# Weights of a DMA-fed decoder layer: one tensor of wide rows, or two tensors that take the loads in turn

### What is the reference?

```python
D_MODEL = 2048; SEQ = 512; DEPTH = 1; HEAD_DIM = 64; N_HEADS = 32; N_KV = 4
SWA_WINDOW = 128
D_FF = 256 * math.ceil(8 * D_MODEL / (3 * 256))
def swiglu_ffn(x, w_gate_up, w_down):
    g, u = jnp.split(x @ w_gate_up, 2, axis=-1)
    return (jax.nn.silu(g) * u) @ w_down
...
    y = swa_sink_attention(x, a_w_in[j], a_sinks[j], a_w_out[j])
    x = layer_norm(DEEPNORM_ALPHA * x + y, ln_g[i, 0], ln_b[i, 0])
    x = layer_norm(DEEPNORM_ALPHA * x + swiglu_ffn(x, ffn_w_gate_up[i], ffn_w_down[i]), ln_g[i, 1], ln_b[i, 1])
```

### What does the change do?

The loads are dealt out in turn to two tensors: loads 0, 2, 4, ... lie side by side in `w_even`, loads 1, 3, 5, ... in `w_odd`. The order of the loads, their sizes, their places in the ring and their waits stay as they are. Each tensor is padded so that its row is an odd multiple of 4,096 bytes: 700,416 bytes (171 times) and 684,032 bytes (167 times), where the row of the one tensor was 1,380,352 bytes (337 times).

```diff
--- before.py
+++ after.py
@@ -22,7 +22,10 @@
 MASKED = 1.0e30
 BANK = 512
 
-ROW_GAP = 1024
+ROW_STEP = 1024
+
+
+LANES = 2
 PIECE_COLS = 4 * BANK
 
 
@@ -80,7 +83,11 @@
     return loads
 
 
-def trunk_rows(nc, head_rows, x_halo, ln2_in, w_rows, ff_chunks, out):
+def load_cols(stream, load):
+    return sum(piece.cols for piece in stream[load.first:load.first + load.count])
+
+
+def trunk_rows(nc, head_rows, x_halo, ln2_in, w_even, w_odd, ff_chunks, out):
     T = out.shape[0] // 2
     D = 2 * out.shape[1]
     KD = D // P
@@ -128,7 +135,12 @@
 
     AT = [0]
     for load in LOADS:
-        AT.append(AT[-1] + sum(STREAM[load.first + b].cols for b in range(load.count)))
+        AT.append(AT[-1] + load_cols(STREAM, load))
+    ROW_AT = []
+    lane_end = [0] * LANES
+    for n in range(len(LOADS)):
+        ROW_AT.append(lane_end[n % LANES])
+        lane_end[n % LANES] += AT[n + 1] - AT[n]
 
     def landed_before(n):
 
@@ -137,7 +149,8 @@
 
     def source(n):
 
-        return w_rows[:, AT[n]:AT[n + 1]]
+        lane = (w_even, w_odd)[n % LANES]
+        return lane[:, ROW_AT[n]:ROW_AT[n] + AT[n + 1] - AT[n]]
 
     with ExitStack() as ctx:
         def sb(name, shape, dt=F32, scope=ctx):
@@ -845,8 +858,15 @@
         else:
             name, parts = of_kind[piece.kind]
             rows.append(shared[name][parts * piece.chunk + piece.part])
-    rows.append(np.zeros((P, ROW_GAP), np.float32))
-    shared = {"ln2": shared["ln2"], "w_rows": np.concatenate(rows, axis=1)}
+    lanes = [[], []]
+    for n, load in enumerate(loads_of(stream)):
+        lanes[n % LANES].extend(rows[load.first:load.first + load.count])
+    shared = {"ln2": shared["ln2"]}
+    for name, lane in zip(("w_even", "w_odd"), lanes):
+        steps = -(-sum(part.shape[1] for part in lane) // ROW_STEP) // 2 * 2 + 1
+        gap = steps * ROW_STEP - sum(part.shape[1] for part in lane)
+        lane.append(np.zeros((P, gap), np.float32))
+        shared[name] = np.concatenate(lane, axis=1)
     sinks = np.repeat(np.asarray(inputs["a_sinks"])[0].reshape(-1, 2).T, T, axis=0)
     ln1 = np.stack([np.asarray(inputs[n])[0, 0].reshape(2, KD // 2, P).transpose(2, 1, 0) for n in ("ln_g", "ln_b")],
                    axis=1).reshape(P, 2 * KD)
@@ -865,7 +885,7 @@
         })
 
     nc = bacc.Bacc("TRN2", target_bir_lowering=False, num_devices=1)
-    order = ["head", "x_halo", "ln2", "w_rows"]
+    order = ["head", "x_halo", "ln2", "w_even", "w_odd"]
     args = [nc.dram_tensor(f"in_{n}", maps[0][n].shape, F32, kind="ExternalInput").ap() for n in order]
     result = nc.dram_tensor("out_rows", (2 * T, D // 2), F32, kind="ExternalOutput").ap()
     trunk_rows(nc, *args, ff_chunks, result)
```

### What did one profiled run look like?

How to read it: one execution, slowest core, us unless ns; L and a number is a source line. 1 busy time by engine, 2 the same in 40 slices (tenths; PEclk the granted TensorE clock), 3 DMA queues, 4 the chain that set the end, 5 groups by cost and what they waited for, 6 DMA issues and landing times.

```text
span 533.6 us, 4147 instructions; the slowest of 8 cores (529.6 to 533.6 us)
## 1 busy us (share of the span) xinstructions
PE 425.0 (80%) x1826; PEld 152.9 (29%) x1826; DVE 35.2 (7%) x113; ACT 33.3 (6%) x84; POOL 23.8 (4%) x42
## 2 busy tenths in 40 slices
PE   0999989995867795876978778978668677887886
PEld 0343334532222241311322222313113122232232
DVE  0201142304000000000000000000000000000003
ACT  0000132210010000000000000000000000000011
POOL 3840000000000000000000000000000000000000
PEclk9999999998888898877777867778888888778787
DMA  8999999999999999999999999999999999999993
GB/s 240 332 340 341 343 346 343 341 339 349 341 341 342 343 344 343 350 338 346 341 340 348 339 349 347 341 344 344 346 346 341 346 335 343 348 348 339 337 332 137
DMA packets 11833, 178.66 MB, mean 335 GB/s; under 512 B 1316, under 2 KB 2084, under 8 KB 3112
## 3 DMA queue, kind: packets, MB, share of 16 engines
q1 hardware_dynamic: 11520, 177.14, 96.7%
q10 hardware_dynamic: 296, 1.26, 0.7%
HBM read 177.87 MB, written 0.52 MB: 334 GB/s over the span
## 4 chain that ended last, share of the span: by engine, by line
DMA 88%; PE 11%; issue 0%; ACT 0%; DVE 0%; SPq 0%; ACTq 0%
DMA raw<-in_w_rows 86%; PE ps L594 3%; PE ps L609 2%; DMA y_row<-in_ln 2%; PE ps L599 1%; PE ps L730 1%; PE ps L619 1%; PE ps L631 1%; PE ps L700 0%; PE ps L648 0%; PE ps L702 0%; PE ps L649 0%; PE ps L721 0%; ACT y_row L422 0%; SPq L290 0%
## 5 line engine op out<-in xcount | busy, mean ns | idle before, releaser
L609 PE MATMUL ps<-raw,x1t 128*64 128x512 f32 x704 | 205.4, 738 | 73.6 <-DMA raw<-in_w_rows 73.6
L609 PEld LDWEIGHTS ps<-raw,x1t 128*64 128x64 f32 x704 | 57.2, 163 | 209.7 <-issue 107.9
L619 PE MATMUL ps<-raw,hm 128*64 128x384 f32 (+2 forms) x480 | 90.3, 529 | 11.3 <-DMA raw<-in_w_rows 11.3
L619 PEld LDWEIGHTS ps<-raw,hm 128*64 128x64 f32 x480 | 37.2, 158 | 72.2 <-issue 60.8
L619 PE MATMUL ps<-raw,o_cols 128*64 128x512 f32 x128 | 29.8, 598 | 1.9 <-DMA raw<-in_w_rows 1.9
L609 PE MATMUL ps<-raw,head 128*64 128x512 f32 x128 | 29.4, 599 | 0.0
L535 DVE TENSOR_TENSOR hm<-sg,ps 128x256 f32<-128x256 f32 x11 | 4.6, 422 | 373.4 <-ACT sg L388 373.4
L381 ACT ACTIVATE gu_rows<-ps 128x512 f32<-128x512 f32 x11 | 6.6, 597 | 343.0 <-PE ps L609 343.0
L321 POOL TENSOR_SCALAR bias<-head 64x192 f32<-64x192 f32 x32 | 21.9, 684 | 9.4 <-DMA head<-in_head 6.9
L594 PE MATMUL ps<-raw 128*128 128x512 f32 x32 | 17.1, 685 | 0.0
L730 PE MATMUL ps<-y_row,pick 4*128 4x512 f32 x8 | 7.2, 1072 | 12.5 <-DMA y_row<-in_ln 12.5
(11 more groups left out here) (81 smaller groups left out, 108.9 us busy)
## 6 DMA issues: line engine op xcount, KB each, us to landing
raw<-in_w_rows SPq DMA_DIRECT2D x34, 3072.0 KB, 18.4
raw<-in_w_rows SPq DMA_DIRECT2D x29, 2048.0 KB, 12.2
raw<-in_w_rows SPq DMA_DIRECT2D x4, 1024.0 KB, 10.4
raw<-in_w_rows SPq DMA_DIRECT2D x4, 512.0 KB, 11.4
raw<-in_w_rows SPq DMA_DIRECT2D x2, 768.0 KB, 11.3
raw<-in_x_halo ACTq DMA_DIRECT2D x1, 1024.0 KB, 10.3
head<-in_head SPq DMA_DIRECT2D x1, 632.0 KB, 8.8
raw<-in_w_rows SPq DMA_DIRECT2D x4, 128.0 KB, 10.0
```

What stands on the lines that cost most here:

```text
L609: step = nc.tensor.matmul(ps[half(h), bank, :], lhs(piece.part, b), slot[:, columns(2 * b + h)], start=first, stop=last)
L619: step = nc.tensor.matmul(ps[half(h), bank, 0:width], lhs, slot[:, cols], start=first, stop=last)
```

### How long did it take before?

| | |
|---|---|
| median of 3 runs | 534.47 us (534.14 to 535.48) |
| the profiled execution's own time | 535.41 us |
| its span on the slowest core | 533.6 us |
| spans of the eight cores | 529.6 to 533.6 us |
| granted TensorE clock of the cores | 0.850 to 0.916 |
| busy: PE, DVE, ACT, POOL | 80%, 7%, 6%, 4% of the span |
| HBM read and written by the core | 177.87 MB, 0.52 MB |
| mean rate over the span | 334 GB/s |

### What was predicted before the run?

The prediction took the stream of weights to bound the kernel. It summed about 13 us of fill and first loads, 177 MB at 344 GB/s and about 10 us of end, all unchanged, to 534.3 us, between 528 and 541.

### Did it help?

New time over old: 1.0025, so close to no change.

The change made the kernel slower by a little: 535.68 us, median of 26 runs (534.6 to 537.09), against 534.4 us (533.6 to 535.89) before. The ratio is 1.0025, 95% interval [1.0018, 1.0032], so 1.3 us.

A forecast was written before the change was run, and what follows sets the result against it.

The forecast's parts named there:

- the weight stream bounds the kernel: From 13 to 500 us: DMA share 0.99 or 1.00, 339 to 345 GB/s, TensorE busy 50 to 58 us of 66 or 67.
- nothing is added: Weight loads: no byte or transfer added or removed; order, sizes and waits stay, and the number of packets should too.
- odd multiples of 4 KB: Row steps, old 337 and new 171 and 167 times 4,096 bytes: rows should spread over low address bits alike.
- the rate stays at 344 GB/s: Whole weight stream, roughly 515 us: rate expected unchanged; 1% of rate would be 5 us.
- The same argument: Row addresses: steps that are odd multiples of 4 KB spread rows alike, so the rate stays at 344 GB/s.
- The sum: Whole kernel: fill and first loads about 13 us, 177 MB at 344 GB/s, end about 10 us, all unchanged; 534.3 us.
- 13 us of fill: Start of the kernel: fill and first loads take about 13 us, unchanged.
- 10 us of end: After the last load: the end takes about 10 us, unchanged.
- The strongest way to the other side: Whole stream: two tensors in turn open memory at more places, 344 to 339 GB/s, 542 us; slower given 0.25.
- The spread between stretches: Stretches of the run before: 339 to 345 GB/s, some 1.7%, taken as the size another address pattern may have.

### Why was the prediction wrong?

The prediction was no change, 534.3 us, because nothing but addresses changes and every odd multiple of 4 KB between rows was held to be equally good. The kernel became slower by 0.25% [0.18%, 0.32%], 535.68 us against 534.4 us. The main cause is the distance between the rows of the weights, while the loads take turns between two tensors: with the steps that the change brought, the same packets take a little longer in all. With these steps, 171 and 167 times 4,096 bytes, both set to 173 by padding, and all else as changed, the mean span of the eight cores fell from 1.79 us (± 0.42) to 0.50 us (± 0.40) above the kernel before run beside them, a difference of 1.29 us (± 0.49). With both set to the old 337, in runs whose kernel before took 534.3 to 534.4 us, it fell from 1.16 us (± 0.27) to 0.41 us (± 0.30).

- **That the weight stream bounds the kernel held from 67 us on.** On the slowest core, before and after, the DMA share of the stretches read from 13 to 400 us is 0.99 or 1.00 and the rate 339 to 345 GB/s. The prediction said that TensorE is busy for 50 to 58 us of 66 or 67, but from 13 to 67 us it is busy for all 54 of 54 us, and there the chain of waits before goes through it. The Trainium skill states in HBM Reference, Specifications (TRN2), that two cores share one stack of memory and that each has about 358 GB/s of it. The trace agrees with a limit just above what it shows.
- **That nothing is added held too.** The queue of the loads has 11,520 packets and 177.14 MB before and after, and the time of an execution beyond the slowest core's span is 1.8 us in both.
- **The step that failed is the one from "odd multiples of 4 KB" to "the rate stays at 344 GB/s".** The prediction took every odd multiple as equally good. They aren't. With both tensors' rows 341 times 4,096 bytes apart, odd as well, and the loads in turn, the kernel took 1.35% more time than before [0.99%, 1.72%], a mean span 6.54 us (± 1.18) longer. With 337 in the same place, in another set and on another chip, it took 0.08% more [-0.03%, 0.20%]. With 341 for half of the loads and 337 for the others it was 4.34 us (± 0.85). An even multiple isn't ruinous either: the kernel before, one tensor and no turns, took 0.42% more [0.27%, 0.56%] with 336 instead of 337.
- **That the time came within 1.4 us of the forecast is owed to the steps that the change happens to have.** The same argument allows 341 times 4,096 bytes, where the kernel took 6.4 us more than before.
- **The sum doesn't give its result.** Its terms, 13 us of fill, 177 MB at 344 GB/s and 10 us of end, make 538 us and not 534.3; the loads already run in the first 13 us, at 239 GB/s on the slowest core. The forecast rested on before plus nothing, so this doesn't touch it.
- **The strongest way to the other side was named, and was right in part.** It said that two tensors read in turn open memory at more places, and put 542 us on it, from the spread between stretches of one run. Which places of memory are open no run shows. Taking turns costs far less, and not in every layout: 0.41 us (± 0.30) with two tensors of the old step, 0.63 us (± 0.27) within one tensor, 0.50 us (± 0.40) with both steps at 173, and 0.04 us (± 0.30) when the odd loads of that last kernel lie 24,576 bytes further into their rows. Two tensors with short rows, 169 times 4,096 bytes, that are not taken in turn cost nothing that can be measured (0.00 us, ± 0.32). So the turns at good steps carry at most about half of the loss, and the rest comes with the steps.
- **The spread between stretches says nothing about this change.** The 339 to 345 GB/s are the spread within one trace, 1.7%; the move of the mean was 0.25%, under 1 GB/s, which no single profile shows: the profiled execution of after (535.13 us) is faster than that of before (535.41 us). Another address pattern did move the time by 1.35%, which is inside the 1.7% that the prediction took as the size of such a move.

What stays open: which of the two short steps costs, 171 or 167, or that they differ, and whether they cost anything without turns. In wide rows inequality is not what costs, since two equal steps of 341 lost 6.54 us; in short rows that wasn't tried. Each edit of a step in the kernels with two tensors also moves the place where the second tensor starts, and no run tells these two apart; only the loss with 336 instead of 337 was measured in one tensor. Why one distance is worse than another is not shown either. A pattern in the numbers isn't to be trusted: three times 341 is 1,023 and three times 171 is 513, each next to a power of two, while three times 337, 169 or 173 is 1,011, 507 or 519; but three times 336 is 1,008, further from 1,024 than 1,011 is, and 336 was the slower one.

The Trainium skill states in DMA: Bandwidth & Descriptors, Latency and other measured facts, that row pitches at large powers of two slow copies down and that 4 KiB of padding on such a pitch brought the full rate back, and it calls the mechanism an inference. By that rule the pitch without padding, 336 times 4,096 bytes and so a multiple of 64 KB but no power of two, need not lose anything. Here 4 KB of padding helped on this pitch too: without it the kernel lost 0.42%. No run here has a pitch at a power of two. That every odd multiple of 4 KB is safe was the prediction's own step, and 341 refutes it with 1.35%.

### What carries over to other kernels?

When a kernel is bound by a stream from memory, the distance between the rows that its engines read at once is a parameter of its own, to be measured and not judged by being odd or even: here 337 and 341 times 4,096 bytes, in two tensors with the loads in turn, lie 1.3% apart in their ratios to before, though from different sets and chips, and 336 and 337 in one tensor 0.4%, at equal bytes, packets and order. Loads that follow each other as neighbours in memory, at steps of 337 or 169, gave the shortest times; reading in turn from two far places cost about 0.1% at good steps, and nothing that can be measured in one layout. A difference of a quarter of a per cent isn't found in two profiles; take the mean of all cores' spans over many executions, and enlarge the suspected cause until it stands out.

### What was unexpected of the hardware?

Two tensors with a row step of 1,396,736 bytes, read in turn, were 6.5 us slower than one tensor with its 1,380,352 bytes, a difference of 1.2% in the step, with the DMA share still at 0.99 and the rate at 335 and 336 GB/s in two windows of the middle. The effect is on all cores: their mean spans with that step lay between 539.8 and 542.8 us, those of the kernel before beside them between 533.8 and 534.9 us. And the same kernel before took 534.29 us on one chip and 542.99 and 537.55 us in two sets on another, a spread of 8.7 us, which is more than any change here made, so only kernels run beside each other can be compared.
